# The last three row blocks of the last expert as one group with the second token tile by output half, the first selection one block later, the stores in halves

## The chip, the core and the metric

One core of one Trainium2 chip runs the whole kernel. The engines are TensorE (PE; PEld is its weight load), VectorE (DVE), ScalarE (ACT), GpSimd (POOL) and SyncE (SP), which here only issues transfers. Each engine works through its own instructions in order and waits on counting semaphores; the transfers of SP's queue run on the core's 16 DMA engines. The metric is the device time in microseconds, median of several runs. Before the change: 1119.9 us (3 runs, 1119.52 to 1128.27).

## What is computed

Two encoder layers over 256 tokens of width 1024, in float32. Only the end of the second layer matters here: each token goes to two of eight experts, and the sum is normalised.

```
def moe_swiglu(x, w_router, w_gate, w_up, w_down):
    logits = (x @ w_router).astype(jnp.float32)
    top_v, top_i = lax.top_k(logits, TOP_K)
    gates = jax.nn.softmax(top_v, axis=-1)
    combine = jnp.sum(jax.nn.one_hot(top_i, N_EXPERTS, dtype=jnp.float32) * gates[..., None], axis=-2)
    out = jnp.zeros_like(x)
    for e in range(N_EXPERTS):
        out = out + combine[..., e:e + 1].astype(x.dtype) * swiglu(x, w_gate[e], w_up[e], w_down[e])
    return out
...
x = layer_norm(DEEPNORM_ALPHA * x + f, ln2_g[l], ln2_b[l])
```

## The kernel before, in words

**Blocks and splits.** Weights come in blocks of 1 MB (128 partitions x 2048 float32), one SP transfer each, into seven buffers. For a large expert (more than 32 tokens) a block is split: ACT copies it to `w_hi` (rounded to the matmul's reduced format), DVE subtracts to make `w_lo`, and PE makes three products (hi x hi, lo x hi, hi x lo). `NH` = 3 slots of `w_hi` and `w_lo` exist, used in turn. Small experts (at most 32 tokens, gathered) are multiplied in full float32 straight from the buffer.

**The order.** With this data the expert phase is one pass of a list `TRIO` of 210 units, one block each: two large experts ("L", 0 and 1) with three small ones ("S", 0 to 2) interleaved. Each engine runs its own `run_units` over the list. The list opens with four L units (gate 0, gate 1, up 0, up 1 of expert 0), then three S units. It ends: S 2 down 13 (index 205), L 1 down 10, 11, 12, 13 (206 to 209). "Down" units are row blocks: `row_units` goes over token tile 0, then tile 1, and in each makes both output halves of 512 columns. Units 208 and 209 are one call with group [12, 13]: tile 0 of both, then tile 1 of both; 206 and 207 are calls of one block. In a group all blocks' `w_hi` and `w_lo` must be there together.

**Counters.** PE raises `unit_used` once per unit, when its second tile is done, and `bank_done` for three of the last four output pieces (q = 2 x tile + half, in PSUM banks 0 to 3). ACT and DVE split ahead: the last block's split waits until unit 206 is used.

**Selection and gather.** `first_selection` on DVE makes the gate weights and, with `select(0)`, the 0/1 matrix that picks the first small expert's tokens; it stands behind the low split of the first block. On PE, `gathers_behind` puts `gather_rows(0)` (8 products of 256 columns) behind unit 0, and the two transposes of `gather` behind unit 1; ACT copies the results (`gathered_rows`, `gathered`). The first S unit waits for them.

**Scatter.** A small expert's result is scattered back to the tokens by four products, quarters 0 to 3, into banks 6, 7, 5, 5. `scatter_units` puts quarters 0, 1, 2 behind unit 206 and quarter 3 behind unit 207 for the last small expert. Since 2 and 3 share bank 5, `bank5_read` lets PE wait for the semaphore `added` up to the addition of quarter 2. DVE adds in the order: split of the last block, quarters 0, 1, 2, quarter 3, L pieces q0 and q1.

**The end.** SP (L700) waits until `unit_used` covers unit 207 (`LAST_LOAD_USED` = -2, so two units before the end of the list), then issues the two transfers of the last norm's gain and bias rows, broadcast to all partitions, into a weight buffer (L702, L703, semaphore `gb_last`), then waits for each tile of the output and stores it (L706). DVE: `final_norm(0)` on tile 0, where `normalise` first waits for `gb_last`; then `last_additions` of q2 and q3; then `final_norm(1)`. POOL makes the inverse root (L759) between. `link` makes DVE wait for its own instruction's completion.

Of the kernel before, what the change touches and what calls it, by code (L numbers as in the profile page):

```python
# [21 lines left out]
P = 128  # L22
D = 1024
SEQ = 256
NT = SEQ // P
# [130 lines left out]
assert all(u % NRE == 0 for u in (U_TRIO, U_PAIR, U_REST)) and L_TRIO % NH == 0 and L_PAIR % NH == 0 and F_DENSE % CW == 256  # L156
assert F_EXP == COL_AT[-1] + WIDE and TILE_AT[-1] % 2 == 0
# [50 lines left out]
def encoder(nc, x, w_in, w_out, beta_mix, diff_lambda, diff_norm_g, na_rpb, ln1_g, ln1_b, ln2_g, ln2_b,  # L208
            ffn_w_gate, ffn_w_up, ffn_w_down, moe_w_router, moe_w_gate, moe_w_up, moe_w_down, table, out):
    ctx = ExitStack()  # L210
    with ctx:
# [202 lines left out]
        dve_step = sem("dve_step")  # L414
        out_done = sem("out_done")
# [156 lines left out]
        def _(sp):  # L572
# [534 lines left out]
        def _(dve):  # L1107
# [183 lines left out]
            def normalise(ln, tt, v, gains):  # L1291

                if tt == 0:
                    dve.wait_ge(gb_last, 32)
                link(nc.vector.scalar_tensor_tensor(v, v, mean_var[:, tt, 0:1], gains[:, 0, :],
                                                    ALU.subtract, ALU.mult))
                dve.wait_ge(rstd_ready, ln * NT + tt + 1)
                nc.vector.scalar_tensor_tensor(v, v, rstd[:, tt:tt + 1], gains[:, 1, :],
                                               ALU.mult, ALU.add).then_inc(ln_done, 1)

# [223 lines left out]
            def large_split(at, load, o, off, off_l):  # L1524

                m = BASE_MOE + o
                if o == 0 and at is LARGE_AT["trio"]:
# [3 lines left out]
                    first_selection()  # L1531
# [3 lines left out]
                                        w_hi[:, m % NH, :].bitcast(F32), ALU.subtract).then_inc(lo_done, 1)  # L1535

# [140 lines left out]
            with dve.If(more < 1):  # L1677
                e = dve.value_load(work[0:1, 1:2], min_val=0, max_val=NE - 1)
                dve.wait_ge(added, added_at(TRIO, "L", 1, 1) + ADDED_0)
# [23 lines left out]
        def _(pe):  # L1703
# [80 lines left out]
            def row_units(n, group, last, xh, xl, tts, banks, off=0, tile_ready=None, next_tile=None,  # L1784
                          after=0):


                for tt in tts:
                    for g, i in enumerate(group):
# [22 lines left out]
                        if next_tile and g == after and tt != tts[-1]:  # L1812
                            next_tile(tt + 1)

# [441 lines left out]
            def run_units(units, load, off, off_l, use, large, small, done):  # L2256
# [31 lines left out]

                rows_behind(-1)
                gather_behind(-1)  # L2290
                for u, (who, i, kind, c, part) in enumerate(units):
# [29 lines left out]
                    elif who == "L" and c < N_DOWN - 2:  # L2321
# [45 lines left out]
                    for spot, k, quarters in spots:  # L2367
                        if spot == u:
                            pe.wait_ge(y_in, fix(small + k + 1))
                            bank5_read()  # L2370
                            for q in quarters:
                                scatter(q)
                            made["adds"] = added_at(units, "S", k, quarters[-1])
# [40 lines left out]
```

## Time and profile before

| | |
|---|---|
| median of 3 runs | 1119.9 us (1119.52 to 1128.27) |
| the profiled execution | 1121.18 us, its span 1119.3 us |
| PE busy | 1090.5 us (97%) |
| DVE / ACT / POOL busy | 600.0 / 452.6 / 43.8 us |
| HBM read | 301.55 MB, 270 GB/s over the span |
| chain that ended last | PE 84%, DMA 5%, DVE 5%, ACT 3%, issue 2% |
| costliest group | L1706 PE, w_hi with xT_hi, 780 products of 128x512, 309.2 us, mean 398 ns |

The page's times are microseconds from the start of the span. A PE product's duration overlaps its successor's, so two starts side by side tell what one costs. The profile names the releaser of a wait in square brackets. The seconds that decide here are few: the expert phase starts at about 488 us, and the last product starts at about 1109 us.

### The profile page before, as it was taken

How to read it: one execution, taken by the hardware profiler on the slowest of the kernel's cores; microseconds unless marked ns; L12 is line 12 of the kernel's file. 1: busy time of each engine (PE TensorE's matmuls, PEld its weight loads, DVE VectorE, ACT ScalarE, POOL GpSimd, SP SyncE). 2: the span in 40 equal slices, each digit the busy share in tenths (PEclk: the TensorE clock that was granted, in tenths of full speed). 3: DMA queues.
4: the chain of work that ended last, by engine and by line, in shares of the span. 5: the costliest groups of instructions: out<-in, count | busy, mean ns of one | idle time of the engine just before them, and what ended most of it. 6: DMA issues, size and time to landing. Idle time of an engine off the chain costs nothing.

```text
span 1119.3 us, 14277 instructions
## 1 busy us (share of the span) xinstructions
PE 1090.5 (97%) x5773; PEld 808.2 (72%) x5773; DVE 600.0 (54%) x672; ACT 452.6 (40%) x550; POOL 43.8 (4%) x45
## 2 busy tenths in 40 slices
PE   7999999999999999999999999999999999999996
PEld 6777878888887788876676766666675766667564
DVE  3887675445457976675444434543443345345325
ACT  4655554443335566244434342333333333433220
POOL 3000020000005000000000000000000000000001
PEclk9999999999999999989999999999999999999998
DMA  9943266555555712169999989899998989999872
GB/s 297 354 154 113 92 193 205 187 188 164 176 186 175 240 43 98 38 253 393 348 385 372 372 321 408 309 386 379 365 395 340 406 312 393 361 365 369 338 300 78
DMA packets 97995, 303.71 MB, mean 271 GB/s; under 512 B 5082, under 2 KB 7272, under 8 KB 97920
## 3 DMA queue, kind: packets, MB, share of 16 engines
q1 hardware_dynamic: 95520, 295.19, 71.3%
q0 software_dynamic: 2112, 6.87, 2.1%
q8 instruction: 50, 0.82, 0.3%
q10 hardware_dynamic: 288, 0.63, 0.1%
q14 instruction: 25, 0.20, 0.1%
HBM read 301.55 MB, written 1.12 MB: 270 GB/s over the span
## 4 chain that ended last, share of the span: by engine, by line
PE 84%; DMA 5%; DVE 5%; ACT 3%; issue 2%; DVEq 0%; POOL 0%; POOLq 0%; SPq 0%; ACTq 0%
PE bank L1706 22%; PE bank L1707 21%; PE bank L2209 8%; PE bank L2235 7%; PE bank L1806 6%; PE bank L1778 3%; DMA raw<-in_moe_w_down 3%; PE bank L1896 2%; PE bank L2005 2%; PE bank L2245 2%; PE bank L1990 1%; PE bank L1922 1%; DMA raw<-in_w_in 1%; PE bank L2169 1%; DVE w_lo L1534 1%
## 5 line engine op out<-in xcount | busy, mean ns | idle before, releaser
L1706 PE MATMUL bank<-w_hi,xT_hi 128*128 128x512 f32 (+1 forms) x780 | 309.2, 398 | 0.0
L1534 DVE TENSOR_TENSOR w_lo<-raw,w_hi 128x2048 fp32r<-128x2048 f32 x73 | 167.3, 2291 | 250.2 <-ACT w_hi L986 250.2
L1707 PE MATMUL bank<-w_hi,xT_lo 128*128 128x512 f32 (+1 forms) x780 | 300.1, 386 | 0.0
L986 ACT ACTIVATE w_hi<-raw 128x2048 fp32r<-128x2048 f32 x73 | 139.6, 1913 | 243.8 <-PE bank L2209 151.7
L1119 DVE TENSOR_TENSOR w_lo<-raw,w_hi 128x2048 fp32r<-128x2048 f32 x62 | 141.9, 2291 | 102.3 <-ACT w_hi L802 102.0
L1706 PEld LDWEIGHTS bank<-w_hi,xT_hi 128*128 128x128 f32 x780 | 146.6, 188 | 51.1 <-issue 16.3
L1707 PEld LDWEIGHTS bank<-w_hi,xT_lo 128*128 128x128 f32 x780 | 146.8, 188 | 26.8
L802 ACT ACTIVATE w_hi<-raw 128x2048 fp32r<-128x2048 f32 x64 | 122.6, 1917 | 97.2 <-PE bank L1778 45.0
L1706 PE MATMUL bank<-w_hi,hT_hi 128*128 128x512 f32 x312 | 124.4, 399 | 1.4 <-issue 1.4
L1707 PE MATMUL bank<-w_hi,hT_lo 128*128 128x512 f32 x312 | 121.8, 390 | 0.0
L2209 PE MATMUL bank<-w_lo,xT_hi 128*128 128x512 f32 x440 | 118.0, 390 | 0.0
L2209 PEld LDWEIGHTS bank<-w_lo,xT_hi 128*128 128x128 f32 x440 | 82.6, 188 | 17.8
L1806 PE MATMUL bank<-w_lo,hT_hi 128*128 128x512 f32 x312 | 83.5, 389 | 0.0
L1706 PEld LDWEIGHTS bank<-w_hi,hT_hi 128*128 128x128 f32 x312 | 58.5, 188 | 26.3 <-issue 13.1
L2235 PE MATMUL bank<-raw,xs 128*32 128x512 f32 x568 | 69.2, 598 | 0.2 <-DMA raw<-in_moe_w_gate 0.2
L1806 PEld LDWEIGHTS bank<-w_lo,hT_hi 128*128 128x128 f32 x312 | 58.6, 188 | 12.4
L1707 PEld LDWEIGHTS bank<-w_hi,hT_lo 128*128 128x128 f32 x312 | 58.6, 188 | 11.5
L1896 PE MATMUL bank<-w_lo,xT_hi 128*128 128x512 f32 x192 | 52.0, 393 | 0.0
L1778 PE MATMUL bank<-w_lo,xT_hi 128*128 128x512 f32 (+1 forms) x192 | 47.3, 372 | 0.0
L759 POOL TENSOR_TENSOR rstd<-var_eps,tab 128x1 f32<-128x1 f32 x8 | 9.0, 1121 | 934.2 <-DVE var_eps L1288 934.2
L1534 DVE TENSOR_TENSOR w_lo<-raw_last,w_hi 128x2048 fp32r<-128x2048 f32 x10 | 22.9, 2292 | 40.0 <-ACT w_hi L986 40.0
L1896 PEld LDWEIGHTS bank<-w_lo,xT_hi 128*128 128x128 f32 x192 | 36.6, 191 | 8.1
(243 smaller groups left out, 1119.7 us busy)
## 6 DMA issues: line engine op xcount, KB each, us to landing
raw<-in_moe_w_gate SPq DMA_DIRECT2D x60, 1024.0 KB, 9.0
raw<-in_moe_w_down SPq DMA_DIRECT2D x60, 1024.0 KB, 9.3
raw<-in_moe_w_up SPq DMA_DIRECT2D x59, 1024.0 KB, 8.2
raw<-in_w_in SPq DMA_DIRECT2D x23, 1024.0 KB, 9.0
raw<-in_ffn_w_gate SPq DMA_DIRECT2D x11, 1024.0 KB, 5.1
raw<-in_ffn_w_up SPq DMA_DIRECT2D x11, 1024.0 KB, 5.1
raw<-in_ffn_w_down SPq DMA_DIRECT2D x11, 1024.0 KB, 5.0
raw_last<-in_moe_w_up SPq DMA_DIRECT2D x11, 1024.0 KB, 8.5
```

What stands on the lines that cost most here:

```text
L802: nc.scalar.activation(w_hi[:, n % NH, :], raw[:, n % NR, :], ACT.Copy).then_inc(hi_done, 1)
L986: nc.scalar.activation(w_hi[:, m % NH, :], block_buffer(j), ACT.Copy).then_inc(hi_done, 1)
L1119: nc.vector.tensor_tensor(w_lo[:, n % NH, :], raw[:, n % NR, :], w_hi[:, n % NH, :].bitcast(F32), ALU.subtract).then_inc(lo_done, 1)
L1534: nc.vector.tensor_tensor(w_lo[:, m % NH, :], block_buffer(load[at[o]]), w_hi[:, m % NH, :].bitcast(F32), ALU.subtract).then_inc(lo_done, 1)
L1706: nc.tensor.matmul(o, hi, wh, start=start, stop=False)
L1707: nc.tensor.matmul(o, lo, wh, start=False, stop=False)
L1778: ins = nc.tensor.matmul(o, xh[:, kt, t], wl[:, k, :], start=False, stop=kt == KT - 1)
L1806: ins = nc.tensor.matmul(bank[:, banks[2 * tt + ch], :], xh[:, 2 * i + k, t], wl[:, 2 * k + ch, :], start=False, stop=i == last and k == 1)
L1896: ins = nc.tensor.matmul(o, xT_hi[:, kt, t], wl[:, k, :], start=False, stop=kt == KT - 1)
L2005: ins = nc.tensor.matmul(bank[:, 5, col:col + HD], probT[:, ga % 2, i * NT + kt, :], proj[:, kt, v0 + h * HD:v0 + (h + 1) * HD], start=(kt ...
L2209: ins = nc.tensor.matmul(bank[:, 2 * tt + h, :], xT_hi[:, kt, t], wl[:, k, h * CW:(h + 1) * CW], start=False, stop=kt == KT - 1)
L2235: ins = nc.tensor.matmul(bank[g * SMALL:(g + 1) * SMALL, b, :], xs[:, part * (4 // nh) + g // nh, :], w[:, g, :], start=part == 0, stop=pa ...
```

## The change

Four edits, on one path each.

1. `first_selection` moves on DVE from behind the first block's low split to behind the second's; `gathers_behind` gives unit 1 in place of unit 0 for the first gather.
2. For the last large expert, row blocks 11, 12, 13 form one call of `row_units` with `last_by_half`: tile 0 of all three, then tile 1's half 0 of all three, then tile 1's half 1 of all three. `unit_used` of all three units is raised in the pass of half 1. The scatter of quarter 3 is called after block 11 of tile 0.
3. `final_norm` works by halves; for tile 1 each half is added and its statistics taken as it comes. It waits for `gb_last` in the same place.
4. The stores are four of 512 columns, each behind its own `out_half`.

```diff
@@ gathers_behind
-            first = {-1 if units is REST else 0: 0}
+            first = {-1 if units is REST else 1: 0}
@@ SP
             for tt in range(NT):
-                sp.wait_ge(ln_done, 2 * NT * DEPTH - NT + tt + 1)
-                sp.dma_start(out[0, tt * P:(tt + 1) * P, :], acc[:, tt, :]).then_inc(out_done, 16)
-            sp.wait_ge(out_done, 16 * NT)
+                for h in range(2):
+                    cols = slice(h * CW, (h + 1) * CW)
+                    sp.wait_ge(out_half, 2 * tt + h + 1)
+                    sp.dma_start(out[0, tt * P:(tt + 1) * P, cols], acc[:, tt, cols]).then_inc(out_done, 16)
+            sp.wait_ge(out_done, 16 * 2 * NT)
@@ DVE large_split
-                    first_selection()
                     return
...
+                if o == 1 and at is LARGE_AT["trio"]:
+                    first_selection()
@@ DVE
-            def final_norm(tt):
-                norm_sums(3, tt, acc[:, tt, :])
-                normalise(3, tt, acc[:, tt, :], last_rows)
+            def final_norm(tt, half_added=None):
+
+                halves = (slice(0, CW), slice(CW, D))
+                for h in range(2):
+                    if half_added:
+                        half_added(h)
+                    ins = nc.vector.bn_stats(stats[:, tt, 6 * h:6 * h + 6], acc[:, tt, halves[h]])
...
+                dve.wait_ge(gb_last, 32)
+                for h in halves:
+                    link(nc.vector.scalar_tensor_tensor(acc[:, tt, h], acc[:, tt, h], mean_var[:, tt, 0:1], last_rows[:, 0, h],
+                                                        ALU.subtract, ALU.mult))
+                dve.wait_ge(rstd_ready, (2 * DEPTH - 1) * NT + tt + 1)
+                for h in halves:
+                    nc.vector.scalar_tensor_tensor(acc[:, tt, h], acc[:, tt, h], rstd[:, tt:tt + 1], last_rows[:, 1, h],
+                                                   ALU.mult, ALU.add).then_inc(out_half, 1)
...
                 final_norm(0)
-                last_additions(e)
-                dve.wait_ge(added, 20 + ADDED_0)
-                final_norm(1)
+
+                def half_added(h):
+
+                    add_large(e, 2 + h, 1, BASE_MOE + U_TRIO)
+                    dve.wait_ge(added, made + h + 1)
+
+                final_norm(1, half_added)
@@ PE row_units, behind the loop over the other tiles
+                if not last_by_half:
+                    return
+                t = slice(tts[-1] * P, (tts[-1] + 1) * P)
+                for ch in range(2):
+                    o = bank[:, banks[2 * tts[-1] + ch], :]
+                    for g, i in enumerate(group):
...
+                        if ch == 1:
+                            ins.then_inc(unit_used, 1)
+                        elif i == last:
+                            ins.then_inc(bank_done, 1)
@@ PE run_units
+                        if c == N_DOWN - 3 and units is TRIO and i == 1:
+                            row_units(m, [c, c + 1, c + 2], N_DOWN - 1, hT_hi, hT_lo, range(NT), range(2 * NT), off_l,
+                                      next_tile=lambda tt: scatters_behind(u), last_by_half=True)
+                            continue
...
-                    elif who == "L" and c == N_DOWN - 2:
+                    elif who == "L" and c == N_DOWN - 2 and not (units is TRIO and i == 1):
```

The order of DVE's instructions at the start of the expert phase, before: the first block's half split, the selection (its first and last compute rows here, with others between), then the second block's split.

```order
L1529 TENSOR_TENSOR w_lo<-raw,w_hi 128x1024 [waits hi_done]
L1510 TENSOR_SCALAR gate<-e_diff 128x2 [waits diff_exped]
...
L1501 TENSOR_SCALAR tab<-tab,key 128x128
L1534 TENSOR_TENSOR w_lo<-raw,w_hi 128x2048 [waits hi_done]
L1534 TENSOR_TENSOR w_lo<-raw_last,w_hi 128x2048 [waits hi_done]
```

The same place after the change:

```order
L1523 TENSOR_TENSOR w_lo<-raw,w_hi 128x1024 [waits hi_done]
L1527 TENSOR_TENSOR w_lo<-raw,w_hi 128x2048 [waits hi_done]
L1504 TENSOR_SCALAR gate<-e_diff 128x2 [waits diff_exped]
L1505 RECIPROCAL gate<-gate 128x2 [waits dve_step]
L1506 TENSOR_TENSOR gate<-gate,e_diff 128x2 [waits dve_step]
```

The second block's split now stands ahead of the whole selection, and only the third block's waits behind it.

PE's instructions at the end of the list, before: the last products of block 11 of tile 0 (w_lo), block 11 of tile 1, the scatter of quarter 3 (`up_s` with `tab`), then block 12.

```order
L1806 MATMUL bank<-w_lo,hT_hi 128x512 [waits lo_done]
L1806 MATMUL bank<-w_lo,hT_hi 128x512 x3
...
L1806 MATMUL bank<-w_lo,hT_hi 128x512 x4
L2253 MATMUL bank<-up_s,tab 128x512 [waits rows_in,g_in,selT_in,added,s_in,y_in]
L1706 MATMUL bank<-w_hi,hT_hi 128x512 [waits hi_done]
```

After the change, the same scatter, from block 11 of tile 0 to block 12 of tile 0; and further on, one block's pass for one output half of tile 1.

```order
L1822 MATMUL bank<-w_lo,hT_hi 128x512 [waits lo_done]
L1822 MATMUL bank<-w_lo,hT_hi 128x512 x3
L2286 MATMUL bank<-up_s,tab 128x512 [waits rows_in,g_in,selT_in,added,s_in,y_in]
L1722 MATMUL bank<-w_hi,hT_hi 128x512 [waits hi_done]
...
L1841 MATMUL bank<-w_lo,hT_hi 128x512 x2
L1722 MATMUL bank<-w_hi,hT_hi 128x512
L1723 MATMUL bank<-w_hi,hT_lo 128x512
L1722 MATMUL bank<-w_hi,hT_hi 128x512
L1723 MATMUL bank<-w_hi,hT_lo 128x512
L1841 MATMUL bank<-w_lo,hT_hi 128x512 x2
```

The scatter of quarter 3 has one tile of block 11 between it and quarter 2 where it had two, and six passes of six products (three for each half) end the list.

DVE's and SP's ends, after the change: DVE's first use of the row `gb_last`, with all of tile 1 behind it, and SP's last transfers.

```order
L1672 BN_STATS stats<-acc 128x6
L1674 BN_AGGR mean_var<-stats 128x2 [waits dve_step]
L1675 TENSOR_SCALAR var_eps<-mean_var 128x1 [waits dve_step]
L1679 SCALAR_TENSOR_TENSOR acc<-acc,mean_var,raw 128x512 [waits gb_last]
L1679 SCALAR_TENSOR_TENSOR acc<-acc,mean_var,raw 128x512 [waits dve_step]
L1683 SCALAR_TENSOR_TENSOR acc<-acc,rstd,raw 128x512 [waits rstd_ready,dve_step]
L1683 SCALAR_TENSOR_TENSOR acc<-acc,rstd,raw 128x512
L1581 ISA [waits bank_done]
L1581 SCALAR_TENSOR_TENSOR acc<-bank,comb,acc 128x512
```

```order
L704 DMA raw<-in_ln_g 128x1024 [waits unit_used]
L705 DMA raw<-in_ln_b 128x1024
L710 DMA out_x<-acc 128x512 [waits out_half] x4
```

The norm's work on tile 0 keeps its place ahead of tile 1's additions, and the row transfers keep their wait on `unit_used` and their place ahead of the stores.

## Rows read from the trace of the kernel before

**Rows 1.** The page's head: span of the profiled execution
```profile
span 1119.3 us, 14277 instructions
```

**Rows 2.** Waits of PE, 495 to 1119: line, releaser, us, times, longest
```profile
PE bank L2245 <- DMA raw<-in_moe_w_down: 1.7, 3, 0.8
PE bank L2146 <- DVE tab L1501: 1.7, 1, 1.7
```

**Rows 3.** Stretches: us, busy PE, PEld, DVE, ACT, POOL, clock, DMA share, GB/s
```profile
495.00:550.00 55.00, 54.55 (x292) 39.00 (x293) 30.33 (x25) 23.66 (x23) 0.00 (x0) 1.00 0.97 369
850.00:900.00 50.00, 49.19 (x274) 33.32 (x273) 17.48 (x10) 15.82 (x13) 0.00 (x0) 1.00 1.00 390
```

**Rows 4.** Timeline of PE, start of the phase: start, us, instruction [idle before]
```profile
492.58 1.20 PE L2186 MATMUL bank<-w_lo,xT_hi 128*128 128x512 f32 x4
495.44 1.07 PE L2146 MATMUL bank<-xtok,tab 128*32 128x256 f32 x16 [1.67 <-DVE tab L1501]
496.45 0.50 PE L1706 MATMUL bank<-w_hi,xT_hi 128*128 128x512 f32 x1
```

**Rows 5.** Timeline of DVE and ACT, same place
```profile
491.30 1.23 DVE L1529 TENSOR_TENSOR w_lo<-raw,w_hi 128x1024 fp32r<-128x1024 f32 x1 [1.68 <-ACT w_hi L977]
...
494.82 0.48 DVE L1501 TENSOR_SCALAR tab<-tab,key 128x128 f32<-128x128 f32 x2 [0.89 <-DVE key L1521]
495.22 2.28 DVE L1534 TENSOR_TENSOR w_lo<-raw,w_hi 128x2048 fp32r<-128x2048 f32 x1
...
490.64 1.92 ACT L986 ACTIVATE w_hi<-raw 128x2048 fp32r<-128x2048 f32 x1 [0.26 <-DMA raw<-in_moe_w_gate]
```

**Rows 6.** Stretch in which PE stood at the start, columns as in rows 3
```profile
493.60:495.40 1.80, 0.18 (x1) 0.00 (x0) 0.87 (x5) 1.66 (x1) 0.00 (x0) 1.00 1.06 389
```

**Rows 7.** Timeline of PE, the last four blocks
```profile
1093.77 1.07 PE L1806 MATMUL bank<-w_lo,hT_hi 128*128 128x512 f32 x4
...
1097.49 1.12 PE L2253 MATMUL bank<-up_s,tab 64*128 64x512 f32 x2
...
1098.54 0.50 PE L1706 MATMUL bank<-w_hi,hT_hi 128*128 128x512 f32 x1
...
1104.13 0.39 PE L1706 MATMUL bank<-w_hi,hT_hi 128*128 128x512 f32 x1
...
1108.66 1.07 PE L1806 MATMUL bank<-w_lo,hT_hi 128*128 128x512 f32 x4
```

**Rows 8.** Timeline of DVE, the last split and the additions of quarters 0 to 2
```profile
1092.03 2.29 DVE L1534 TENSOR_TENSOR w_lo<-raw,w_hi 128x2048 fp32r<-128x2048 f32 x1 [5.49 <-ACT w_hi L986]
...
1094.23 2.06 DVE L1586 SCALAR_TENSOR_TENSOR acc<-bank,comb,acc 128x512 f32<-128x512 f32 x3
```

**Rows 9.** SP's issues of the last norm's rows, and KB, us to landing
```profile
1097.59 0.35 SPq L702 DMA_DIRECT2D raw<-in_ln_g  x1
1098.00 0.42 SPq L703 DMA_DIRECT2D raw<-in_ln_b  x1
...
raw<-in_ln_b SPq DMA_DIRECT2D x1, 512.0 KB, 5.1
```

**Rows 10.** Timeline of DVE, tile 1's additions and norm
```profile
1110.12 1.40 DVE L1586 SCALAR_TENSOR_TENSOR acc<-bank,comb,acc 128x512 f32<-128x512 f32 x2
...
1113.19 1.27 DVE L1295 SCALAR_TENSOR_TENSOR acc<-acc,mean_var,raw 128x1024 f32<-128x1024 f32 x1
...
1114.98 1.28 DVE L1298 SCALAR_TENSOR_TENSOR acc<-acc,rstd,raw 128x1024 f32<-128x1024 f32 x1 [0.52 <-POOL rstd L759]
```

**Rows 11.** Timeline of DVE, an earlier norm that works by halves
```profile
465.97 1.53 DVE L1307 SCALAR_TENSOR_TENSOR xtok<-xtok,mean_var,acc 128x512 f32<-128x512 f32 x2
467.53 1.42 DVE L1311 SCALAR_TENSOR_TENSOR xtok<-xtok,rstd,acc 128x512 f32<-128x512 f32 x2
```

**Rows 12.** The stores: issue to landing; and the stretch with the last one
```profile
DMA to landing us min/median/max: 2.6/3.7/4.8
...
1117.00:1118.00 1.00, 0.00 (x0) 0.00 (x0) 0.00 (x0) 0.00 (x0) 0.00 (x0) 0.50 0.91 369
```

More of the change, by code:

```diff
@@ L156 @@
 assert all(u % NRE == 0 for u in (U_TRIO, U_PAIR, U_REST)) and L_TRIO % NH == 0 and L_PAIR % NH == 0 and F_DENSE % CW == 256
+assert [unit[0:4] for unit in TRIO[-3:]] == [("L", 1, "down", N_DOWN - 3 + g) for g in range(3)] and NH == 3
 assert F_EXP == COL_AT[-1] + WIDE and TILE_AT[-1] % 2 == 0
@@ L414, in encoder @@
         dve_step = sem("dve_step")
+        out_half = sem("out_half")
         out_done = sem("out_done")
@@ L1289, in norm_sums @@
                                         ALU.add).then_inc(var_ready, 1)
[L1291 to L1299, printed above, removed]
             def normalise_halves(ln, tt, v, gains, between=None):
@@ L1678, in _ @@
                 e = dve.value_load(work[0:1, 1:2], min_val=0, max_val=NE - 1)
-                dve.wait_ge(added, added_at(TRIO, "L", 1, 1) + ADDED_0)
+                made = added_at(TRIO, "L", 1, 1) + ADDED_0
+                dve.wait_ge(added, made)
                 final_norm(0)
-                last_additions(e)
-                dve.wait_ge(added, 20 + ADDED_0)
-                final_norm(1)
+                def half_added(h):
+                    add_large(e, 2 + h, 1, BASE_MOE + U_TRIO)
+                    dve.wait_ge(added, made + h + 1)
+                final_norm(1, half_added)
             steps[0] = steps_ahead
@@ L1784, in row_units @@
             def row_units(n, group, last, xh, xl, tts, banks, off=0, tile_ready=None, next_tile=None,
-                          after=0):
-                for tt in tts:
+                          after=0, last_by_half=False):
+                for tt in tts[0:len(tts) - 1] if last_by_half else tts:
                     for g, i in enumerate(group):
@@ L1813, in row_units @@
                             next_tile(tt + 1)
+                if not last_by_half:
[4 more added lines that the diff above has]
+                    for g, i in enumerate(group):
+                        wh = w_hi[:, (n + g) % NH, :].rearrange("p (k n) -> p k n", k=4)
+                        wl = w_lo[:, (n + g) % NH, :].rearrange("p (k n) -> p k n", k=4)
+                        for k in range(2):
+                            with_hi(o, xh[:, 2 * i + k, t], xl[:, 2 * i + k, t], wh[:, 2 * k + ch, :], False)
+                        for k in range(2):
+                            ins = nc.tensor.matmul(o, xh[:, 2 * i + k, t], wl[:, 2 * k + ch, :], start=False,
+                                                   stop=i == last and k == 1)
+                        if ch == 1:
+                            ins.then_inc(unit_used, 1)
+                        elif i == last:
+                            ins.then_inc(bank_done, 1)
             def feed_forward(ub, w, w_col, cb, xh, xl, tts, off=0, off_c=0, first=None, gathering=None, last_added=None):
@@ L2287, in gather_behind, with scatters_behind @@
                         made["gather"] += 1
+                def scatters_behind(u):
+                    for spot, k, quarters in spots:
+                        if spot == u:
+                            pe.wait_ge(y_in, fix(small + k + 1))
+                            bank5_read()
+                            for q in quarters:
+                                scatter(q)
+                            made["adds"] = added_at(units, "S", k, quarters[-1])
                 rows_behind(-1)
@@ L2366, in run_units @@
                         gather_behind(u - 1)
[L2367 to L2373, printed above, removed]
+                    scatters_behind(u)
             use_trio, use_pair, use_rest = (16 * u // NRE for u in (U_TRIO, U_PAIR, U_REST))
```

4 lines of the change are left out of this document (added).

## Prediction

> **What bounds the kernel now.** I read the page's head for the span, 1119.3 us [rows 1], then PE's waits in the expert phase, then the stretches, then the timelines of the two places that the diff touches. PE waited for named releasers only a few times after 495 us: 1.7 us for weight transfers (three waits) and 1.7 us for the selection matrix (one wait) [rows 2]. In the stretches PE is busy for 54.55 of 55 us and, where the transfers run at their fullest, 49.19 of 50 [rows 3]. So PE sets the pace from 488 us to its last product. A microsecond of PE idle time taken out early should arrive at the end, unless transfers take over; behind the last product the chain is DVE, POOL and the store.
>
> All sums below are in the times of the profiled execution of before (span 1119.3 us, device time 1121.18 us); at the end I add the difference to the median of 1119.9 us.
>
> **Edit 1, the first selection (gain).** PE issues the last four products of unit 0 at 492.58 and the gather's first product at 495.44; block 1 begins at 496.45 [rows 4]. What a product costs I take from the end of the list: from 1104.13 to 1108.66 lie 20 products [rows 7], 0.2265 us each, so 2.72 us for a block of one tile (12) and 1.36 us for a half of it (6). Unit 0's four products are over at 492.58 + 0.91 = 493.49. After the change block 1 can begin there. Is its data there? Its high part is ready at 490.64 + 1.92 = 492.56 [rows 5]. Its low part, 2.28 us on DVE, starts when the half split ends (491.30 + 1.23 = 492.53) and is ready at about 494.9; PE wants it after eight products, at 493.49 + 1.81 = 495.30. Margin 0.4 us. Then the selection, which took from 492.53 to 495.30 [rows 5], runs to about 497.7. PE wants the matrix after both tiles of block 1, at 493.49 + 5.44 = 498.9. Margin 1.2 us. The gather still costs what it did, 1.0 us plus about 0.1 for the switch. Gain: 496.45 - 493.49 - 1.1 = 1.85 us; I take **-1.85**.
>
> What stands behind the moved work: on DVE block 2's low split, now ready at 497.7 + 2.28 = 500.0, wanted after block 2's eight high products, at about 500.1 + 1.8; margin 1.9 us. On ACT the copy of the gathered rows now stands behind one more split of 1.92 us, and is wanted only when unit 2 ends at about 505.5. On SP nothing moves; the transfers that wait for block 1's low part may go 2.6 us earlier, the one that waits for block 2's about 0.3 us later. If the cover of 0.4 us is gone, only the excess counts. Lower bound of the gain: the named wait of 1.67 us less those 0.4 us, so 1.2; upper: 2.0.
>
> **Edit 2, the group of three (loss).** Two things.
>
> First the scatter of quarter 3. Before, PE reached it at 1097.49, after both tiles of block 11. Now it follows tile 0: the four last products start at 1093.77, so PE is there at 1094.7 [rows 7]. But `bank5_read` makes it wait until quarter 2 has been added out of the same bank. DVE is at the last block's split from 1092.03 and at the three additions from 1094.23 to 1096.29 [rows 8], and nothing in the change moves them. PE stands until 1096.29 + 0.1 = 1096.4: a new stall of **+1.7**. Everything behind waits on PE's queue. From the scatter to block 12 it is 1.05 us as before (1097.49 to 1098.54 [rows 7]), so block 12 of tile 0 starts at 1097.45, 1.09 earlier than before; tile 1 then starts at 1104.13 - 1.09 = 1103.04 instead of at 1104.13, but has three blocks left, not two. PE's last product ends at 1108.66 + 1.07 = 1109.73 before, and at 1109.73 - 1.09 + 2.72 = 1111.36 after.
>
> The stall could be thought to cost the clock. At the start of the phase PE stood 1.8 us and the granted clock was 1.00 throughout [rows 6], the 2.4 GHz level, so I count nothing.
>
> Second, and this is the term that carries the forecast: `unit_used` for unit 207. SP waits for exactly this count before it fetches the last norm's rows. Before, PE had left unit 207 at 1097.49 for the scatter [rows 7] and SP issued at 1097.59 and 1098.00; the second transfer landed 5.1 us after its issue, at 1103.1 [rows 9], early enough that tile 0's whole norm was done when DVE took up tile 1 at 1110.12 [rows 10]. After the change block 11's count is raised in the last pass, two half blocks before PE's end: 1111.36 - 2 x 1.36 = 1108.64. SP issues at once, at 1108.7 and 1109.1, and the rows are there at 1109.1 + 5.1 = **1114.2**. Queued behind DVE's wait for `gb_last` is all that DVE has left: the norm of tile 0, both additions and both statistics of tile 1, and tile 1's norm. SP's stores stand behind that. What covered 5.5 us of transfer before is gone.
>
> From 1114.2 on:
> - norm of tile 0 by halves: 1.56 (465.97 to 467.53) and 1.42 [rows 11], 2.98: 1117.2
> - tile 1's two additions, two statistics and small steps, from 1110.12 to 1113.19 [rows 10], 3.07; they are the same operations in another order: 1120.2. That they could have run at PE's pace earns nothing, DVE is not there.
> - to the multiply-add, 1113.19 to 1114.98 [rows 10], 1.79; halves take 1.56 and POOL's root about as long, so the same: 1122.0
> - multiply-add by halves, 1.42 [rows 11]: 1123.4
> - store and end: before from 1114.98 + 1.28 = 1116.26 to 1119.3, 3.04. The last store is now 256 KB in place of 512 KB; at 369 GB/s [rows 12] 0.7 less: 2.34. Together 1125.8
>
> The sum: 1125.8 - 1.85 = 1123.9, against 1119.3, **+4.6 us**. On the median: 1119.9 + 4.6 = **1124.5 us**.
>
> The Trainium skill (DMA: Bandwidth & Descriptors, section on the anatomy of one DMA) puts a transfer at about 2.0 us fixed plus its bytes at 436 GB/s, for POOL's path. By that the two row transfers, 1.05 MB, would be in 4.4 us after the first issue. This case's trace has 5.5 us (1097.59 to 1103.1) for the same two transfers on SP's path; by the page's figure, an estimate, the sum would be 1.1 us lower, at 1123.4.
>
> **Bounds of the unknown terms.** Landing of the rows: transfers of 512 KB in this region took between 2.6 and 5.1 us to land [rows 9, 12], so the term could be 2.5 smaller; the nearest row is the same transfer at 5.1, which I take, and up to 1 us more if they meet something. First store of tile 1's half: between nothing and 0.7 saved. Stall at the scatter: between 1.5 and 2.1.
>
> **The rivals.**
> *A, the rows are not late (other side).* If DVE had the rows by about 1107, tile 0's norm (2.98) and half 0 of tile 1 (one addition, one statistic, about 1.4) would be over when PE ends at 1111.36. Then only half 1 is left: 3.07 - 1.4 = 1.7, sub-multiply at 1113.1, then 1.79, 1.42 and 2.34: 1118.6, less 1.85: 1116.8, that is 1117.4 on the median, 2.5 us faster than before. For it speaks that the group by halves is built so. Against it: SP issued 0.1 us after PE went on from unit 207 before [rows 7, 9], so the count does decide, and it is raised at 1108.6 now. It decides if the rows land before 1107.0, 7 us earlier than I get. Chance 0.06.
> *B, the scatter does not stall.* If the three additions were not behind the last split, all of PE's tail and the rows would come 1.7 us earlier: 1122.8. Against it: DVE runs them back to back with the split [rows 8]. Chance 0.08.
> *C, the gain at the start does not arrive.* Transfers run at a share of 0.97 from 495 to 550 and 1.00 from 850 to 900 [rows 3]. If they bound PE in some stretch, an earlier PE only waits longer for its block, and the 1.85 us are lost: 1126.4. For it speaks PE's 1.7 us of waits for transfers; against it that these are three waits in 600 us, and that SP's issues wait for buffers that PE frees, so they move along. Chance 0.14.
> *D, the stall drops the clock.* At the lower level a product takes about twice as long; for the some 60 products behind the stall that is up to 12 us: about 1136. Rows 6 speak against it. Chance 0.02.
>
> **How the numbers follow.** My forecast has 0.70: 1122.5 to 1126.5 from the bounds of its terms. The range for 8 in 10 takes in B and C and about 1 us for the measurement: 1121.3 to 1127.4. A and D stay outside. A change of 1%, 11 us, is about what a measurement of this kernel can tell from none. Nothing but D is above it, nothing reaches it below: faster 0.01, same 0.96, slower 0.03.
>
> **What would show it.** Right: PE's L2286 product of quarter 3 with idle time before it of about 1.7 us, released by DVE's addition; SP's issue of the norm's rows some 2.7 us before PE's last product ends; DVE's first sub-multiply with about 8 us of idle time before it, released by the row transfer (tile 0 leaves PE at about 1103, and two additions and two statistics take 3.07: 1106, against 1114); no idle time of PE before the first gather, and block 1 about 3 us earlier. Wrong: DVE's sub-multiply of tile 0 without a long wait; a landing much shorter than 5 us; new waits of PE for transfers between 500 and 1080 us that add up to 1.5 us or more.

## The result, and the profile after

The changed kernel took 1127.6 us (median of 20 runs, 1125.9 to 1131.1), the kernel before 1121.2 us (20 runs, 1119.5 to 1128.3). The ratio on record is 1.005, 95% interval [1.0041, 1.0059]: slower by some 5.6 us (the two medians are 6.4 us apart). The forecast was +4.6 us. The median itself lies 0.2 us above the range's upper end of 1127.4; the kernel before also came out 1.3 us above the 1119.9 from which the range was counted.

The profiled execution has a span of 1125.3 us against 1119.3 [rows 1], +6.0. Three views carry the reading. First, PE's waits from 480 us on (line, releaser, us, times, longest):

```profile
PE bank L2286 <- DVE acc L1581: 1.6, 1, 1.6
PE bank L2278 <- DMA raw<-in_moe_w_down: 1.4, 3, 0.7
PE bank L2211 <- DVE w_lo L1483: 0.7, 1, 0.7
```

The wait for the selection matrix [rows 2] is gone; one for DVE's addition, at the scatter, has come; the waits for transfers are 1.4 us where they were 1.7. Second, the timeline of PE at the start of the phase and at the end of the list, and the stretch behind the scatter (columns as in rows 3):

```profile
491.88 1.19 PE L2219 MATMUL bank<-w_lo,xT_hi 128*128 128x512 f32 x4
492.91 0.40 PE L1722 MATMUL bank<-w_hi,xT_hi 128*128 128x512 f32 x1
...
1087.29 1.98 PE L2286 MATMUL bank<-up_s,tab 64*128 64x512 f32 x6
...
1091.14 1.07 PE L1822 MATMUL bank<-w_lo,hT_hi 128*128 128x512 f32 x4
1093.81 1.09 PE L2286 MATMUL bank<-up_s,tab 64*128 64x512 f32 x2 [1.60 <-DVE acc L1581]
1094.84 0.50 PE L1722 MATMUL bank<-w_hi,hT_hi 128*128 128x512 f32 x1
...
1096.17 0.63 PE L1722 MATMUL bank<-w_hi,hT_hi 128*128 128x512 f32 x1
1096.60 0.63 PE L1723 MATMUL bank<-w_hi,hT_lo 128*128 128x512 f32 x1
...
1099.28 0.39 PE L1722 MATMUL bank<-w_hi,hT_hi 128*128 128x512 f32 x1
...
1109.71 0.61 PE L1841 MATMUL bank<-w_lo,hT_hi 128*128 128x512 f32 x2
```

```profile
1095.50:1099.30 3.80, 3.80 (x12) 2.93 (x11) 0.38 (x1) 0.00 (x0) 0.00 (x0) 0.55 0.00 0
```

Unit 0's last four products and block 1 are now 1.03 us apart, with nothing between them, where 3.87 us lay [rows 4]. At the end of the list the stall of 1.60 us stands where it was forecast. Behind it is something that was not: products 0.43 us apart in place of 0.23, at a granted clock of 0.55, nearly all at the lower level, for most of one block. Block 12 of tile 0 takes from 1094.84 to 1099.28, 4.44 us. Before, it took 2.87 us, from 1098.54 [rows 7] to the next block's start:

```profile
1101.41 0.39 PE L1706 MATMUL bank<-w_hi,hT_hi 128*128 128x512 f32 x1
```

Third, DVE and SP, and the landing of the rows:

```profile
1104.94 0.15 DVE L1675 TENSOR_SCALAR var_eps<-mean_var 128x1 f32<-128x1 f32 x1
1113.68 1.54 DVE L1679 SCALAR_TENSOR_TENSOR acc<-acc,mean_var,raw 128x512 f32<-128x512 f32 x2 [8.59 <-DMA raw<-in_ln_b]
...
1121.36 1.41 DVE L1683 SCALAR_TENSOR_TENSOR acc<-acc,rstd,raw 128x512 f32<-128x512 f32 x2
```

```profile
1107.64 0.35 SPq L704 DMA_DIRECT2D raw<-in_ln_g  x1
1108.05 0.97 SPq L705 DMA_DIRECT2D raw<-in_ln_b  x1
1116.04 7.09 SPq L710 DMA_DIRECT2D out_x<-acc  x4
...
raw<-in_ln_b SPq DMA_DIRECT2D x1, 512.0 KB, 5.6
```

SP issues the rows 2.7 us before PE's end (1109.71 + 0.61 = 1110.32), 10 us later than before [rows 9]; DVE stands 8.59 us for them with tile 0's statistics ready, and PE has been done for 3.4 us when it goes on. The line at 1113.68 is the first step of tile 0's norm that needs the rows; the one at 1121.36 is tile 1's last, the counterpart of the last of rows 10.

**How the traces are compared.** Spans of two profiles can differ by several microseconds for reasons ahead of the last stage: the scatter of quarters 0 to 2 starts at 1087.29 us in after and at 1092.77 in the kernel e4 below, though PE does the same work in both up to there. The stretch at the lower clock level around the routing is an example of such a reason, where no edit tried here is at work: from 490 to 495 us the granted clock was 1.00 in before and after, and 0.50 in the kernel e3 below. So the end is measured from a common mark, the start of the scatter of quarters 0 to 2: from there to the end of the span it was 1119.3 - 1089.91 = 29.4 us before and is 1125.3 - 1087.29 = 38.0 us now. All kernels below are in this table; "PE" is from the mark to PE's last end, "DVE" from there to DVE's last end, "store" from there to the end of the span. Each kernel has one trace. Ratios are to runs of the kernel before from the same batch, with 95% intervals.

| kernel | mark to end | PE | DVE | store | ratio |
|---|---|---|---|---|---|
| before | 29.4 | 19.8 | 6.5 | 3.0 | 1 |
| after | 38.0 | 23.0 | 12.5 | 2.5 | 1.005 [1.0041, 1.0059] |
| e1_head_only | 29.4 | 19.8 | 6.5 | 3.0 | 0.9989 [0.998, 0.9999] |
| e2_rows_late | 38.1 | 19.8 | 15.3 | 3.0 | 1.0084 [1.0071, 1.0098] |
| e3_rows_early | 32.8 | 23.1 | 4.9 | 4.9 | 1.0004 [0.9992, 1.0015] |
| e4_rows_early_scatter_later | 29.6 | 19.8 | 4.9 | 5.0 | 0.9991 [0.998, 1.0003] |
| e5_stall_only | 32.7 | 23.1 | 6.5 | 3.1 | 1.004 [1.0024, 1.0055] |
| e6_stall_filled | 36.9 | 21.4 | 12.8 | 2.6 | 1.005 [1.0037, 1.0062] |
| e7_whole_stores | 29.8 | 19.8 | 4.9 | 5.1 | 0.9985 [0.9975, 0.9995] |
| e8_two_by_half | 29.0 | 19.8 | 6.5 | 2.7 | 0.9991 [0.998, 1.0001] |
| e9_pad_pe | 28.8 | 19.8 | 4.9 | 4.2 | 1.0024 [1.0011, 1.0037] |
| e10_pad_dve | 28.6 | 19.8 | 4.9 | 4.0 | 1.004 [1.0025, 1.0055] |
| e11_pad_sp | 29.1 | 19.8 | 4.9 | 4.5 | 0.9984 [0.9968, 1] |

### The profile page after: what moved, and what is told of

It reads as the page before. It is cut to its first block, busy times and chain, and to the rows that moved or that the text cites. A ratio compares the mean times of both kernels' runs of the same rounds, so it can differ in the third digit from the quotient of the medians.

```text
span 1125.3 us, 14282 instructions
## 1 busy us (share of the span) xinstructions
PE 1092.3 (97%) x5773; PEld 809.1 (72%) x5773; DVE 601.2 (53%) x676; ACT 453.1 (40%) x550; POOL 42.3 (4%) x45
## 4 chain that ended last, share of the span: by engine, by line
PE 84%; DMA 6%; DVE 5%; ACT 2%; issue 2%; SPq 0%; DVEq 0%; POOL 0%; ACTq 0%; POOLq 0%
PE bank L1722 22%; PE bank L1723 21%; PE bank L2242 8%; PE bank L2268 7%; PE bank L1822 6%; PE bank L1794 3%; PE bank L1929 2%; PE bank L2278 2%; PE bank L2038 2%; DMA raw<-in_w_in 2%; PE bank L2023 1%; PE bank L1955 1%; DMA raw<-in_moe_w_down 1%; PE bank L2202 1%; DMA raw_last<-in_moe_w_down 1%
## 5 line engine op out<-in xcount | busy, mean ns | idle before, releaser
L1822 PE MATMUL bank<-w_lo,hT_hi 128*128 128x512 f32 x300 | 80.8, 391 | 0.0
```

The source lines that it names most:

```text
L1822: ins = nc.tensor.matmul(bank[:, banks[2 * tt + ch], :], xh[:, 2 * i + k, t], wl[:, 2 * k + ch, :], start=False, stop=i == last and k == 1)
```

## The experiments

The theory: the late rows cost most of the loss, the stall at the scatter the rest, and edit 1 gives back 1.85 us. The rivals: the gain at the start is lost to transfers (C), or the stall costs the clock (D).

**e1_head_only: edit 1 alone.**

```diff
-            first = {-1 if units is REST else 0: 0}
+            first = {-1 if units is REST else 1: 0}
@@ DVE large_split
-                    first_selection()
                     return
...
+                if o == 1 and at is LARGE_AT["trio"]:
+                    first_selection()
```

> The kernel before with edit 1 alone: the first selection behind the second block's low split, the first gather behind unit 1. Theory (an early microsecond of PE arrives at the end, as the prediction had it): PE's wait of 1.67 us before the first gather is gone and the time falls by 1.85 us (1.2 to 2.2). Rival (the weight transfers bound the phase and swallow it): PE's named waits for transfers between 500 and 1090 us grow by about what the start gains, and the time falls by less than 0.7 us.

Measured: ratio 0.9989, -1.2 us with an interval from -2.2 to -0.1 (the medians are 1120.6 and 1122.2 us). PE's waits for transfers were what they had been:

```profile
PE bank L2246 <- DMA raw<-in_moe_w_down: 1.6, 3, 0.7
```

So the gain arrives, and C falls. Its size is 1.85 us within the interval, not settled closer by the times.

**e2_rows_late: the kernel before, with the rows fetched only when all units are used.**

```diff
-LAST_LOAD_USED = max(max(order[0:len(order) - NRE + 1]) + 1 - len(order) for order in LOADS.values())
+LAST_LOAD_USED = 0
```

> The kernel before with one number changed: SP fetches the last norm's gain and bias rows when all 210 units are used, not when 208 are. Nothing else moves. It sets the suspected cost apart from grouping, stall and halves. Theory (the norm of tile 0 stands behind the rows, and all of tile 1 behind it): the rows are issued at about 1109.8 and 1110.2, land at about 1115.5, tile 0's norm begins there and not at 1107.1, and the time rises by 8 us (7 to 9). Rival (DVE's work at the end hides part of it, or the rows land faster when PE has stopped): less than 5 us.

Measured: ratio 1.0084, +9.4 us, and 8.7 us more from the mark to the end. DVE's row is the pattern of the changed kernel, with nothing else changed:

```profile
1111.97 0.35 SPq L702 DMA_DIRECT2D raw<-in_ln_g  x1
...
1118.54 1.28 DVE L1295 SCALAR_TENSOR_TENSOR acc<-acc,mean_var,raw 128x1024 f32<-128x1024 f32 x1 [9.12 <-DMA raw<-in_ln_b]
```

From SP's first issue to DVE's start are 6.6 us; the same two transfers took 5.5 us before.

**e3_rows_early: the changed kernel, with the rows fetched where their buffer is first free.** The threshold counts from the last transfer's buffer, six units before the end, and not from the unit that the old expression finds.

```diff
-LAST_LOAD_USED = max(max(order[0:len(order) - NRE + 1]) + 1 - len(order) for order in LOADS.values())
+LAST_LOAD_USED = max(order[len(order) - NRE] + 1 - len(order) for order in LOADS.values())
```

> The changed kernel with one number changed: SP fetches the rows once the last block of their own buffer is used (204 units with this data), so some 15 to 25 us before the end. Theory (the late rows carry the loss): DVE's wait of 8.6 us is gone, tile 1 begins when its half 0 leaves PE, and the time falls by 7.6 us against the changed kernel, to 1 us (0 to 2) below the kernel before. Rival (the stall at the scatter and the slower products behind it carry half of the loss): at least 2 us above the kernel before.

Measured: ratio 1.0004. That is 5.2 us less than after (1.005 less 1.0004, of 1121 us), and the mark-to-end figure is 5.2 us less too. DVE waits for no row, and ends 4.85 us behind PE and not 12.45: those are the 7.6 us that were expected. But the last store took 4.9 us where it had taken 2.5. The stall and the slow block are unchanged:

```profile
1100.00:1105.00 5.00, 5.00 (x15) 3.82 (x15) 0.75 (x1) 0.00 (x0) 0.00 (x0) 0.66 0.02 3
```

That leaves it 0.4 us above the kernel before (from 0.9 below to 1.7 above), where 1 us below was expected. So the late rows are the bulk of the loss, as forecast, and they hid something at the store.

**e4_rows_early_scatter_later: e3, with the scatter of quarter 3 behind block 12 of tile 0.**

```diff
-                                      next_tile=lambda tt: scatters_behind(u), last_by_half=True)
+                                      next_tile=lambda tt: scatters_behind(u), after=1, last_by_half=True)
```

> As the run with early rows, and the scatter of quarter 3 stands behind block 12 of tile 0 and no longer behind block 11, so that quarter 2 has been added by then. Theory (the stall of 1.6 us lets the granted clock fall, which makes block 12's products of tile 0 cost 1.57 us more): no stall, no slow products, 3.2 us below the run with early rows, 4 us (3 to 5) below the kernel before. Rival (the slow products come by themselves at this place, whatever PE did before): 1.6 us below the run with early rows, with products of 0.43 us pitch somewhere after 1090.

Measured: ratio 0.9991, 1.5 us less than e3 by the ratios (their intervals allow some 2 us on either side), 3.2 us less from the mark to the end. The stall is gone, and with it the slow block: PE's part is 19.8 us, as before. Against the kernel before it is 1.0 us faster (from 2.2 faster to 0.3 slower) in place of the expected 4; what is missing is for the most part in the store, 5.0 us.

**e5_stall_only: the kernel before, with only the scatter of quarter 3 moved to behind tile 0 of block 11.**

```diff
+                        if c == N_DOWN - 3 and units is TRIO and i == 1:
+                            row_units(m, [c], N_DOWN - 1, hT_hi, hT_lo, range(NT), range(2 * NT), off_l,
+                                      next_tile=lambda tt: scatters_behind(u))
+                            continue
```

> The kernel before with only this moved: the scatter of quarter 3 stands behind tile 0 of block 11, not behind tile 1. No group of three, no late rows, no halves. Theory (a stall of 1.6 us at this place lets the granted clock fall for a block): PE waits 1.6 us for the addition of quarter 2, the next block of one tile has products 0.43 us apart, and the time rises by 3.2 us (2.2 to 4.0). Rival (the slow products belong to the group of three): 1.6 us, no slow products.

Measured: ratio 1.004, +4.5 us with an interval from 2.7 to 6.2; from the mark to the end 3.3 us more than before, all of it in PE's part. Rows: the scatter, a product behind it, the first of the next block; and the two stretches, before the stall and behind it.

```profile
1096.27 1.09 PE L2253 MATMUL bank<-up_s,tab 64*128 64x512 f32 x2 [1.60 <-DVE acc L1586]
...
1098.86 0.63 PE L1706 MATMUL bank<-w_hi,hT_hi 128*128 128x512 f32 x1
...
1101.73 0.40 PE L1706 MATMUL bank<-w_hi,hT_hi 128*128 128x512 f32 x1
```

```profile
1092.00:1094.50 2.50, 2.50 (x12) 1.87 (x10) 2.50 (x2) 0.00 (x0) 0.00 (x0) 1.00 0.01 3
1097.60:1101.00 3.40, 3.40 (x10) 2.61 (x9) 0.73 (x1) 0.00 (x0) 0.00 (x0) 0.51 0.02 5
```

The stall alone brings the slow block, in a kernel without any group of three. The cost of this scatter's place is 1.60 us of wait and 1.57 us of clock (4.44 us for the block from 1097.29 to 1101.73, in place of 2.87), nearly twice the forecast's term.

**e6_stall_filled: the changed kernel, with seven products into an unused bank ahead of the scatter.** Their results are used nowhere.

```diff
+                def fill_in(m):
+
+                    for _ in range(7):
+                        nc.tensor.matmul(bank[:, 4, :], xT_hi[:, 0, 0:P], w_hi[:, m % NH, 0:CW], start=True, stop=True)
...
-                                      next_tile=lambda tt: scatters_behind(u), last_by_half=True)
+                                      next_tile=lambda tt: (fill_in(m), scatters_behind(u)), last_by_half=True)
```

> The changed kernel with seven idle products of 512 columns into bank 4, which nobody reads, just ahead of the scatter of quarter 3: PE works through its 1.6 us stall, and loses nothing by it. Theory (what PE does before the fall decides the clock): no products 0.43 us apart behind it, 1.6 us below the changed kernel, so about 4 us above the kernel before. Rival (the stall as such is not what lowers the clock): within 0.3 us of the changed kernel, 5.6 us above the kernel before.

Measured: the mechanism is clear in the trace. PE is busy through the wait and is granted the full clock behind it:

```profile
1095.16 1.75 PE L2325 MATMUL bank<-w_hi,xT_hi 128*128 128x512 f32 x7
1096.92 1.09 PE L2286 MATMUL bank<-up_s,tab 64*128 64x512 f32 x2
```

```profile
1095.20:1096.90 1.70, 1.70 (x8) 1.09 (x7) 1.58 (x3) 0.00 (x0) 0.00 (x0) 1.00 0.00 0
1098.00:1102.00 4.00, 4.00 (x19) 3.31 (x19) 0.75 (x1) 0.00 (x0) 0.00 (x0) 1.00 0.00 0
```

The scatter starts as far behind the mark as in after (6.52 us), and still PE's part is 1.6 us shorter. Of that 1.1 us reaches the end: DVE's part is 0.4 us longer (the rows took 6.4 us from the first issue in place of 6.0). In the times nothing shows: ratio 1.005, as after, and the interval of about 1.4 us on either side does not exclude 1.1. The +4 us that was expected lies just below it (+4.2 to +6.9). The idle time as the cause of the clock's fall rests on the traces, and not on the median.

**e7_whole_stores: e4, with each tile stored whole.**

```diff
-                for h in range(2):
-                    cols = slice(h * CW, (h + 1) * CW)
-                    sp.wait_ge(out_half, 2 * tt + h + 1)
-                    sp.dma_start(out[0, tt * P:(tt + 1) * P, cols], acc[:, tt, cols]).then_inc(out_done, 16)
+                sp.wait_ge(out_half, 2 * tt + 2)
+                sp.dma_start(out[0, tt * P:(tt + 1) * P, :], acc[:, tt, :]).then_inc(out_done, 16)
```

> As the run with early rows and the later scatter, but each tile stored in one transfer of 512 KB as in the kernel before. In that run's profile the last store of 256 KB took 4.5 us to land where the changed kernel's took 2.1: an instruction fetch stood on one of the 16 DMA engines at that moment, and the store's packets of that engine came last. Theory (the fetch meets the last store by its time, and the last store's start decides): the store starts at the same time, meets the same fetch, and the time is within 1 us of that run. Rival (halves bring it on, being two transfers more): the last store lands in 2.6 us, 1.5 to 2 us below that run, 2.5 to 3 us below the kernel before.

Measured: ratio 0.9985, store 5.1 us. The last store's size hardly matters there: with 512 KB the stretch from DVE's end takes 5.1 us, with 256 KB 5.0 us (e4). So the number of stores was not what made it slow.

**e8_two_by_half: the changed kernel, with the group of three taken back to blocks 12 and 13.** Tile 1 is still made by halves, the scatter and the row fetch stand as before.

```diff
-                        if c == N_DOWN - 3 and units is TRIO and i == 1:
...
-                    elif who == "L" and c == N_DOWN - 2 and not (units is TRIO and i == 1):
-                        row_units(m, [c, c + 1], N_DOWN - 1, hT_hi, hT_lo, range(NT), range(2 * NT), off_l)
+                    elif who == "L" and c == N_DOWN - 2:
+                        row_units(m, [c, c + 1], N_DOWN - 1, hT_hi, hT_lo, range(NT), range(2 * NT), off_l,
+                                  last_by_half=units is TRIO and i == 1)
```

> The changed kernel with the group of three taken back to before's group of blocks 12 and 13, tile 1 of these two by output half. The scatter of quarter 3 is then behind both tiles of block 11 as before, and unit 207 is counted in time for the rows. Theory (both losses of the change hang on the group of three alone): no stall, no slow products, no wait for the rows; PE as with edit 1 alone, DVE busy with tile 0 until PE is done, so halves give little; 1.9 us (start) and up to 0.6 us (last store) below the kernel before, together 1.5 to 2.7 us. If its last store meets an instruction fetch, 2 us less of that. Rival (working by halves costs DVE as much as it gives): not below the kernel with edit 1 alone (-0.1%) by more than 0.3 us, or above it.

Measured: ratio 0.9991, that is 1.0 us below the kernel before (from 2.2 below to 0.1 above), where 1.5 to 2.7 were expected, and no different from edit 1 alone (0.9989). From the mark to the end it is 0.4 us less than before, all in the store. Working by halves gains nothing here, since DVE is at tile 0's norm until 1109.62 + 1.42 = 1111.04, behind PE's end at 1110.65:

```profile
1109.62 1.42 DVE L1683 SCALAR_TENSOR_TENSOR acc<-acc,rstd,raw 128x512 f32<-128x512 f32 x2
1110.95 0.75 DVE L1581 SCALAR_TENSOR_TENSOR acc<-bank,comb,acc 128x512 f32<-128x512 f32 x1
```

**What the slow last store meets.** The DMA queues differ between e4 and e8. First e4 (packets, MB, share of 16 engines) in three stretches: 1117.50 to 1119.10, 1119.10 to 1120.45, and 1120.45 to 1121.60. Tile 1's two half stores are 128 packets of 2 KB each; the packets under 512 B are not their data.

```profile
DMA packets 278, 0.51 MB, mean 318 GB/s; under 512 B 30, under 2 KB 30, under 8 KB 278
...
q8 instruction: 1, 0.02, 4.6%
q14 instruction: 1, 0.01, 1.4%
q1 hardware_dynamic: 1, 0.00, 0.0%
...
DMA packets 9, 0.02 MB, mean 14 GB/s; under 512 B 1, under 2 KB 1, under 8 KB 9
```

Then e8, 1116.00 to 1116.80 and 1117.30 to 1119.80:

```profile
q8 instruction: 1, 0.02, 7.4%
...
q1 hardware_dynamic: 288, 0.52, 56.2%
```

In e4 248 of the 256 data packets start within 1.6 us. Then comes a fetch of 16 KB of instructions, from 1119.51 to 1120.50, and no data packet starts beside it. The last 8 packets, as many as one of the 16 DMA engines has of one half store, start one behind the other from the moment at which the fetch is over. In e9, e10 and e11 8 packets wait in the same way, in e3 16, in e7 8 of the 128 packets of 4 KB. In e8 the fetch is over when the store's data starts. In after it met a half store of tile 0, which took 4.0 us to land where the other three took 2.0 to 2.5; nothing waited for that one.

The last such fetch starts 5.4 to 7.4 us behind PE's last end in all 13 traces. So it follows PE's end, whatever DVE does. Where DVE is done 6.5 us behind PE, or later (12.5 to 15.3), the last store misses it: 2.5 to 3.1 us (7 kernels). Where the group of three with early rows brings DVE's end to 4.85 us behind PE, the store meets it: 4.0 to 5.1 us (6 kernels). What the group of three gained, 1.7 us, went there.

The Trainium skill (Runtime: NRT & Kernel Launch, section on instruction fetch mechanics) says that each engine's instructions are refilled in blocks of 16 KiB, 256 instructions, by its own DMA queue, at a cost mostly hidden. The trace agrees on the size for one of its two instruction queues, q8 (50 packets make 0.82 MB); the packets of the other, q14, are half as large (25 make 0.20 MB). A queue for each engine does not show, and here the cost was not hidden.

Three kernels asked whose code it is. Each is e4 with 127 more waits on one engine, all of them satisfied when the first is, which move that engine's later code by half a block: on PE at its start (shown), on DVE ahead of the routing (`logit_psum`), on SP ahead of the first store (`out_half`).

```diff
+            for _ in range(127):
+                pe.wait_ge(ident_in, 16)
             pe.wait_ge(ident_in, 16)
```

> As the kernel with early rows and the late scatter, with 127 more waits at TensorE's start, all of them satisfied as soon as the first is: they only move its later code by half of a 256-instruction block. In the runs so far the last fetch of 16 KB of instructions came 5.4 to 7.5 us after TensorE's end in every kernel, whatever VectorE did then. In the parent the last store's data moved just then, and landed in 4.5 us. If that fetch is of TensorE's code and its place follows the code, it comes at another distance from TensorE's end here, by more than 2 us or not at all, the last store lands in 2.1 to 2.6 us, and the tail from the first scatter to the end is 27.2 us in place of 29.6: a ratio of about 0.997. If the fetch belongs to the end of the program and not to the place in the code, or to another engine, the last store stays at 4.5 us and the ratio at 0.999.

> The same parent, with 127 more satisfied waits on VectorE ahead of the routing, which move VectorE's later code by half a block. If the fetch that meets the last store is of TensorE's code: no change, last store 4.5 us, tail 29.6 us, ratio 0.999. If it is of VectorE's code: the fetch moves against VectorE's last instructions by more than 1 us, the last store lands in 2.1 to 2.6 us. [...]

> The same parent, with 127 more waits on SyncE between the two row loads and the first store. [...] If the fetch is of TensorE's or VectorE's code: last store 4.5 us, ratio 0.999. If it is of SyncE's code: it moves, the last store lands in 2.1 to 2.6 us.

Measured: none of them moved the fetch. It came 6.0 to 6.5 us behind PE's end in all three, against 6.5 to 7.0 in e4, and the last store took 4.2, 4.0 and 4.5 us. So its place is not set by a place in PE's, DVE's or SP's code; ACT's and POOL's code was not moved. What it fetches is open, and so is whether a kernel can move it. That the fetch is what delays the store is read from the packets and from when the two meet, in 6 kernels against 7; no run removed the fetch.

The padding had a price of its own. In e9 PE's first wait is 12.0 us in place of 4.7, in e10 PE waits for the routing:

```profile
PE bank L1736 <- issue: 12.0, 1, 12.0
```

```profile
PE bank L2151 <- DVE chosen L1442: 6.5, 1, 6.5
```

These are 7.3 us for 127 satisfied waits on PE, 57 ns each, and, less the 0.7 us of this wait in e4, 5.8 us on DVE, 46 ns each; hence the ratios of 1.0024 and 1.004. In e11 the first store is issued 3.9 us behind the end of the half that it waits for, and not at once as in e4: 31 ns for each wait on SP, which the last store does not feel.

## Why the prediction was right, and where it was not

**Edit 1: right.** Forecast -1.85. From PE's start of unit 0's last four products to those of block 11, tile 0, the trace has 1091.14 - 491.88 = 599.26 us, before 1093.77 - 492.58 = 601.19 [rows 4, 7]: -1.93. Of this 1.7 us are there by unit 3, whose last products of tile 1 start at 509.86 us in after and at 512.25 before; the gather cost 1.26 us in its new place in place of 1.1. The other 0.2 us comes later in the phase. The other 0.7 us of the earlier start is older than the edit. Neither of the two margins was used up: no wait for block 1's low part, none for the matrix. The times of e1 give -1.2 within [-2.2, -0.1].

**The stall at the scatter: right in place and size,** 1.60 against 1.7, released by DVE's addition of quarter 2.

**"I count nothing" for the clock: this step failed.** The reasoning was that PE had stood 1.8 us at the start of the phase and the clock had stayed at 1.00 [rows 6]. A stop of 1.60 us at the end did cost the level, for most of one block and 1.57 us (after and e5; 1.59 in e3), and with the stop filled it did not (e6). Rival D named the mechanism and priced it far too high: it let all of some 60 products run at the lower level, up to 12 us, and the level came back after some eight. One stop without a fall did not show that the next would be without one.

**The late rows: right in mechanism, 0.5 us small.** SP's issue was forecast two half blocks ahead of PE's end, 2.72 us; it came 2.68 us ahead. The rows landed 6.0 us behind the first issue, not 5.5. The bound of "up to 1 us more" just held (in e2 the second transfer took 6.1 us in place of 5.1). The Trainium skill's figure (DMA: Bandwidth & Descriptors, section on the anatomy of one DMA), by which the two would be in after 4.4 us, an estimate, was further off. Behind the landing, 9.2 us to DVE's end were forecast and 9.1 measured; the last store 2.34 and 2.53.

**The sum.** From the mark to the end: forecast +6.45 (4.6 + 1.85), measured +8.6. The difference of 2.2 us is the clock (1.57), the landing (0.5) and the store (0.2), less 0.1 each for stall and DVE. With edit 1's -1.93 and the 0.7 us from ahead of the phase this is the +6.0 of the spans. The forecast of +4.6 is 1 us below what the ratio gives, at the lower edge of its interval (+4.6 to +6.6); by its terms it was too low by about 2 us for the stretch behind the mark. That the number came near all the same is in part luck: in the profiled execution 0.7 us ahead of the phase covered part of that. The prediction also held 11 us to be about what a measurement of this kernel can tell from none; the interval of the ratio is 1 us to either side.

**Rival A, its own condition.** It said that with rows in time the kernel would be 2.5 us faster than before, the stall at the scatter counted in. e3 is that kernel, and it is 0.4 us slower (from 0.9 faster to 1.7 slower). From the mark to the end the rival has 28.7 us and e3 32.8. What is missing is the clock's 1.6 us and 2.5 us of the last store. Without the stall (e4) the kernel is 1.0 us faster, and the store's part is still missing. Rows 12 held a sign of it: of the two stores of before one took 4.8 us to land and the other 2.6, and two fetches of 16 KB ran beside the first packets of the slow one.

## What to carry to other kernels

When blocks are put together in one group, ask which counters the group raises late and who counts them: here the fetch of two small rows hung on the first of three blocks, and cost more (8.7 us in e2) than the stall and the clock behind it (3.2 us in e5). A wait on the engine that sets the pace can cost more than its length, by what the clock does behind it, so place the waiting instruction behind work that is ready (e4) rather than in front of it. And what is gained behind the last product has to be followed to the last byte of the last store: three rearrangements of that stretch (e4, e7, e8) end within 0.8 us of each other, from the mark to the end.

## What the hardware did that I had not expected

- The clock fell from the 2.4 GHz to the 1.2 GHz level behind a stop of PE of 1.60 us and came back within one block (after, e3, e5). It did not fall in the stop: PE went on at the upper level for 1.4 to 2.0 us first. The stop of 1.67 us at the start of the phase left it at 1.00 [rows 4, 6]. The two differ in what came before: until 488.0 us, 5.8 us ahead of the first stop, PE was at the lower level; ahead of the second it had been at the upper one for 600 us. Why the one cost the level and the other not is open.
- The stretch from DVE's end through the last store of 256 or 512 KB took 4.0 to 5.1 us when a 16 KB fetch of instructions ran beside the store, and 2.5 to 3.1 us when not. The packets that waited for the fetch were one sixteenth of a store; that fetch starts 5.4 to 7.4 us behind PE's last product.
- Two broadcast rows of 512 KB each landed 5.1 to 6.0 us behind the first issue in eleven kernels (5.5 before, 6.0 after), 6.4 us in e6 and 6.5 us in e2. In e2, where they are issued at PE's end, a fetch of instructions ran beside them too.
- A wait that is already satisfied cost some 31 ns on SP (e11), 46 ns on DVE (e10) and 57 ns on PE (e9).
